# Expert weights loaded by halves of the partitions: two transfers of 256 KB for each one of 512 KB

## What was changed

Each transfer of an expert's weights is issued as two, one for partitions 0 to 63 and one for partitions 64 to 127, 256 KB each. Both raise the same semaphore, so that it rises by 32 for each part, and ScalarE waits for both. Units before the experts are loaded as they were. The function `landed` gives the value to wait for: a buffer first counts 16 for each earlier unit that it held, then 32 for each unit of an expert.

```diff
+        def landed(n, e):
+
+            if n < U_MOE and e is None:
+                return 16 * (n // RAW + 1)
+            dense = len(range(n % RAW, U_MOE, RAW))
+            return val(16 * dense + 32 * (n // RAW + 1 - dense), 32 * FFN_UNITS // RAW, e)
+
         def act_split(act, n, e=None):
             s = n % SPLIT
             if n >= SPLIT:
                 act.wait_ge(sem("w_used"), val(n - SPLIT + 1, FFN_UNITS, e))
             for part, cols in enumerate(unit_parts(n)):
-                act.wait_ge(sem(f"raw_landed{n % RAW}_{part}"), val(16 * (n // RAW + 1), 16 * FFN_UNITS // RAW, e))
+                act.wait_ge(sem(f"raw_landed{n % RAW}_{part}"), landed(n, e))
                 nc.scalar.copy(w_hi[:, s, cols], raw[:, n % RAW, cols]).then_inc(sem("w_hi_ready"), 1)
...
                     dst = raw[:, n % RAW, cols].rearrange("p (k n) -> p k n", k=nk)
-                    sp.dma_start(dst, src).then_inc(sem(f"raw_landed{n % RAW}_{part}"), 16)
+                    if n < U_MOE:
+                        sp.dma_start(dst, src).then_inc(sem(f"raw_landed{n % RAW}_{part}"), 16)
+                        continue
+                    for p0 in (0, P // 2):
+                        rows_ = slice(p0, p0 + P // 2)
+                        sp.dma_start(dst[rows_], src[rows_]).then_inc(sem(f"raw_landed{n % RAW}_{part}"), 16)
```

## The computation

```python
def _swiglu(h, w_gate, w_up, w_down):
    return (jax.nn.silu(h @ w_gate) * (h @ w_up)) @ w_down

def _moe(h, router_w, router_b, exp_gate, exp_up, exp_down):
    logits = (h @ router_w).astype(jnp.float32) + router_b.astype(jnp.float32)
    top_val, top_idx = lax.top_k(logits, TOP_K)
    wts = jax.nn.softmax(top_val, axis=-1)
    combine = jnp.sum(jax.nn.one_hot(top_idx, N_EXPERTS, dtype=jnp.float32) * wts[..., None], axis=-2)
    ...
    for e in range(N_EXPERTS):
        y = y + combine[..., e:e + 1] * _swiglu(h, exp_gate[e], exp_up[e], exp_down[e])
    return y
```

## The kernel as it stood

| What | Value |
|---|---|
| median of the runs | 1841.0 us |
| the profiled execution's own time | 1840.1 us |
| its span in the trace | 1838.2 us |
| mean granted clock of TensorE | 0.961 |
| TensorE busy | 1678.1 us, 91% |
| VectorE busy | 1247.9 us, 68% |
| ScalarE busy | 991.5 us, 54% |
| moved by DMA | 436.59 MB, mean 238 GB/s |
| transfers into `raw` from the experts' gate, up and down weights | 176 each, 512.0 KB each |
| their median time from issue to landing | 5.7, 5.7 and 5.2 us |

### One profiled run, no edit

The page is one execution under the profiler, slowest core; times in us unless marked ns, Lnnn a source line. Parts: engine busy times, 40 slices in busy tenths (PEclk is TensorE's granted clock), DMA queues, the critical chain, the costliest instruction groups (busy, mean ns, idle before and its releaser), DMA issues.

```text
span 1838.2 us, 20709 instructions
## 1 busy us (share of the span) xinstructions
PE 1678.1 (91%) x7867; PEld 1386.1 (75%) x7867; DVE 1247.9 (68%) x1518; ACT 991.5 (54%) x1322; POOL 88.7 (5%) x100
## 2 busy tenths in 40 slices
PE   6879989899999979998799998999999989999990
PEld 4767767788778758997687776878887878788780
DVE  5565356755453456766554456989988978998886
ACT  5753354343332342444443435778777767787770
POOL 0003300110000000000000000000000000000003
PEclk8989999999999989999799999999999999999995
DMA  8643235396454335655255557999999999999983
GB/s 310 203 138 116 69 130 165 99 316 247 140 177 138 106 100 168 199 183 183 96 183 180 163 186 269 373 363 376 378 375 370 376 333 356 370 379 375 378 320 114
DMA packets 205244, 436.59 MB, mean 238 GB/s; under 512 B 13391, under 2 KB 46778, under 8 KB 205114
## 3 DMA queue, kind: packets, MB, share of 16 engines
q1 hardware_dynamic: 195050, 398.20, 61.7%
q0 software_dynamic: 8368, 30.42, 4.9%
q10 hardware_dynamic: 1696, 6.29, 0.9%
HBM read 426.59 MB, written 20.86 MB: 243 GB/s over the span
## 4 chain that ended last, share of the span: by engine, by line
PE 73%; DVE 9%; DMA 7%; ACT 5%; issue 4%; POOL 1%; SPq 0%; ACTq 0%; DVEq 0%; POOLq 0%
PE ps L517 22%; PE ps L519 21%; PE ps L518 21%; DVE w_lo L436 5%; DMA raw<-in_exp_gate 3%; ACT w_hi L430 2%; DMA raw<-in_exp_up 2%; PE ps L1164 1%; PE ps L702 1%; PE ps L703 1%; ACT hf L1427 1%; DMA raw<-in_w_mod 1%; PE ps L931 1%; PE ps L730 1%; DVE prod_exp L2165 0%
## 5 line engine op out<-in xcount | busy, mean ns | idle before, releaser
L436 DVE TENSOR_TENSOR w_lo<-raw,w_hi 128x1024 fp32r<-128x1024 f32 (+1 forms) x760 | 893.5, 1217 | 247.3 <-ACT w_hi L430 240.6
L430 ACT CAST w_hi<-raw 128x1024 fp32r<-128x1024 f32 (+1 forms) x760 | 767.4, 1047 | 391.3 <-PE ps L519 269.7
L517 PE MATMUL ps<-w_hi,gT_hi 128*128 128x512 f32 x792 | 317.5, 401 | 19.3 <-DVE w_lo L436 9.2
L519 PE MATMUL ps<-w_hi,gT_lo 128*128 128x512 f32 x792 | 311.6, 393 | 0.0
L518 PE MATMUL ps<-w_lo,gT_hi 128*128 128x512 f32 x792 | 311.1, 393 | 0.0
L517 PE MATMUL ps<-w_hi,prodT_hi 128*128 128x512 f32 x528 | 211.5, 401 | 8.8 <-DVE prod_dense L2165 5.2
L519 PE MATMUL ps<-w_hi,prodT_lo 128*128 128x512 f32 x528 | 207.2, 392 | 0.0
L518 PE MATMUL ps<-w_lo,prodT_hi 128*128 128x512 f32 x528 | 206.8, 392 | 0.0
L517 PEld LDWEIGHTS ps<-w_hi,gT_hi 128*128 128x128 f32 x792 | 150.4, 190 | 53.6 <-issue 11.7
L519 PEld LDWEIGHTS ps<-w_hi,gT_lo 128*128 128x128 f32 x792 | 150.3, 190 | 32.4
L518 PEld LDWEIGHTS ps<-w_lo,gT_hi 128*128 128x128 f32 x792 | 150.5, 190 | 29.5
(11 more groups left out here) (357 smaller groups left out, 1843.7 us busy)
## 6 DMA issues: line engine op xcount, KB each, us to landing
raw<-in_exp_gate SPq DMA_DIRECT2D x176, 512.0 KB, 5.7
raw<-in_exp_up SPq DMA_DIRECT2D x176, 512.0 KB, 5.7
raw<-in_exp_down SPq DMA_DIRECT2D x176, 512.0 KB, 5.2
raw<-in_w_mod SPq DMA_DIRECT2D x96, 512.0 KB, 4.8
y_rows<-in_exp_up POOLq DMA_DIRECT2D x8, 1536.0 KB, 28.8
raw<-in_w_in_conv SPq DMA_DIRECT2D x24, 512.0 KB, 6.3
raw<-in_ffn_gate SPq DMA_DIRECT2D x22, 512.0 KB, 5.2
raw<-in_ffn_up SPq DMA_DIRECT2D x22, 512.0 KB, 5.9
```

The costliest lines, as they stand in the source:

```text
L430: nc.scalar.copy(w_hi[:, s, cols], raw[:, n % RAW, cols]).then_inc(sem("w_hi_ready"), 1)
L436: nc.vector.tensor_tensor(w_lo[:, s, cols], raw[:, n % RAW, cols], w_hi[:, s, cols].bitcast(F32), ALU.subtract).then_inc(sem("w_ready"), 1)
L517: nc.tensor.matmul(out, a[0], b[0], start=start, stop=False)
L519: return nc.tensor.matmul(out, a[1], b[0], start=False, stop=stop)
```

## Forecast, written ahead of the run

After 1100 us TensorE and DMA were taken to bound the kernel almost equally. At half rate 250 MB take 1,266 us, not 680: +590 us at most; two thirds, +390 us, on 1841 us gave 2230 us, range 1850 to 2430.

## Measured

The kernel takes 2171.4 us (median of four runs, 2138.5 to 2175.1) in place of 1840.5 us. The profiled execution took 2175.1 us, its span is 2173.3 us. The forecast was 2230 us, range 1850 to 2430.

What follows compares the result with a forecast made beforehand.

Steps and rivals of the forecast that it cites:

- a slower DMA would be paid at once: Expert stage, mostly after 1100 us: TensorE and DMA are bound almost equally, so a slower DMA becomes the bound at once.
- SyncE's long wait for a free buffer was no slack: Weight queue: the 335.7 us in which SyncE waits for a free buffer are a queue kept full, not slack.
- the bytes and data packets stay the same: Expert weights, 528 transfers of 512 KB: the change leaves their bytes and data packets as they were.
- The size of the loss: Expert stage: +390 us as likeliest; no row has a large 64-partition transfer, so this size was called weak.
- The upper bound: From 1100 us: about 250 MB at 198 GB/s, half of 395, takes 1,266 us in place of 680, +590 us at most.
- two thirds of it: Expert stage: share of the +590 us taken as likeliest, +390 us, since engines may drift apart.
- engines out of step use both halves at once: Expert weight transfers: engines that drift apart by one half transfer would write both SBUF halves at once, so less is lost.
- the forecast's estimate from the ceiling: Expert stage: the Trainium skill's 218 GB/s ceiling for partitions 0 to 63 would give +467 us.
- The strongest case that the forecast made against itself: Expert weights: queued transfers overlap, both halves written at once, rate near 370 GB/s, time stays 1841 us; chance of same 0.08.

## Looking back

### Why the prediction was right, and where a term was off

The forecast was slower by 390 us, 2230 us with a range of 1850 to 2430; the kernel took 2171.4 us in place of 1840.5, 331 us more.

**The main cause** is the destination of each transfer. A transfer goes into partitions 0 to 63 and the next into 64 to 127, and with such destinations the 16 DMA engines get less done while they are just as occupied: 243 GB/s at a share of 1.07 from 1250 to 1400 us, where transfers over all 128 partitions had 374 at 1.02. The kernel moves 242 MB of the experts' stage in 1000 us and not in 670, and these 330 us are nearly all of the difference. With the writes spread over even and odd partitions, everything else as in the change (64 partitions, 256 KB, the same reads), the kernel took 1848.9 us; with the reads spread over even and odd rows and the writes left in halves it took 2156.7 us (2105 to 2177).

**That a slower DMA would be paid at once** was right. Before, from 1250 to 1400 us, TensorE was busy for 149.11 of 150 us with a DMA share of 1.02, and there was no reserve to hide behind. The loads run three buffers ahead at most, so a rate that stays low uses up that lead and it does not come back. The counterpart is the first expert, which asks for less. These windows, 950 to 1100 us, are of the kernel before (first line) and of the kernel after (in the second fence); the last two columns are DMA share and GB/s.

```profile
950.00:1100.00 150.00, 144.35 (x645) 118.47 (x644) 72.68 (x84) 60.92 (x80) 1.04 (x1) 0.98 0.56 179
```

```profile
950.00:1100.00 150.00, 144.35 (x652) 118.55 (x651) 73.39 (x84) 62.54 (x82) 1.04 (x1) 0.99 0.76 180
```

TensorE's busy time is the same to 0.01 us and the rate within 1 GB/s; what rises is the DMA share, from 0.56 to 0.76. The same transfers are harmless at 180 GB/s and cost 330 us where the kernel before used up to 375.

**That SyncE's long wait for a free buffer was no slack** was right. SyncE, which issues the transfers, waited 335.7 us of 450 (1250 to 1700 us) before the change, and that time did not hide the loss. It still waits 193.9 us; the rest of it went into more and longer issues, not into faster loading. A wait for buffers says that the queue is full, not that the queue is fast enough.

**That the bytes and data packets stay the same** was right, with 398.24 MB in the weight queue where it was 398.20, and 8,448 more packets that are all under 512 B. The doubled count of transfers, which the sum put at nothing without a word, does cost nothing that shows: with two transfers of 256 KB over all 128 partitions the kernel took 1844.4 us, a ratio of 1.000. Transfers over 64 partitions that lie in both halves left 8 to 12 us.

**The size of the loss** was the weak term and was somewhat too large. The upper bound let 250 MB after 1100 us pass at half of the best slice of before (half of 395, or 198 GB/s) in place of taking 680 us, +590 us; two thirds of it were forecast, and 331, or 56%, were paid. The forecast stands for 234 GB/s (250 MB in 680 + 390 us); the trace has 242.66 MB in 1000 us, 243 GB/s, 23% over the half. No row stood behind the two thirds, so that the forecast came within 60 us is in part luck. Nor is it shown that a half carries just half of the rate: from 1250 to 1700 us no slice of the change is under 231 GB/s, and none under 220 in the two kernels with twice as long runs into one half.

**That engines out of step use both halves at once** was the reason for taking less than the full loss. It is supported, and half of it is measured. The trace holds the times of the semaphore's steps, 16 for each transfer. The 32 steps of one 512 KB part, from 1250 to 1700 us, are spread over 5.5 us in the change (median of 204 parts, 3.3 to 8.1), where the part itself takes 2.2 us at 243 GB/s; with even and odd partitions they are spread over 2.4 us. The last step of a part, which ends with its upper half, comes 3.4 us (median, never under 1.0) after the first step of the next part, which begins with its lower half. A transfer of 256 KB takes 1.1 us at this rate, so the work on the queue is out of step by about three transfers, and low and high ones are under way together. That this is what lifts the rate above that of one half is inferred: no view here tells which half an engine writes at a time.

What the runs show besides is that order matters with count, size and landing order held: when the second part of a unit takes its upper half first, so that a run into one half is 512 KB and not 256 KB, the kernel takes 2213.0 us and not 2171.4. With both lower halves before both upper ones it took 2234.1 us. But the rate of that last kernel had been expected at 200 to 225 GB/s and was 240, against 249 in the same stretch of the change. Doubling the run takes back little, and how much a half alone would carry in this kernel stays open: it may be well above 198 GB/s, with little left to the overlap. No kernel was tried that loads one half alone.

The Trainium skill, "SBUF — State Buffer", section "Door 1: The DMA port swizzle (why `[64,N]` ≈ `[32,N]`)", gives partitions 0 to 63 eight of the 16 ports with a ceiling of about 218 GB/s, and picks the half by bit 6 of the partition number. The runs agree in kind: even and odd partitions each hold both values of that bit, and keep 360 to 365 GB/s from 1250 to 1400 us. In size they were milder: the forecast's estimate from the ceiling, worked out for the same 250 MB, was +467 us, and 331 were measured. The same page, section "Can I just issue two DMAs to hit both halves?", has two transfers serialize at +6% over one, and says that only a transfer over all 128 partitions reaches all ports. The measurements differ: many alternating 256 KB transfers kept 243 GB/s, which is 11% over the page's 218 (another base than the page's single transfer), and transfers over 64 even and 64 odd partitions lost only 0.4 to 0.6% of the kernel's time.

The strongest case that the forecast made against itself, that queued transfers would overlap so fully that the rate stays near 370 GB/s, did not come true: the rate was 243.

### What to carry to other kernels

Cut a transfer into SBUF within the partitions (by columns, or by blocks of rows that lie side by side in a partition), not by partitions: here that cut cost nothing, and the cut into partition halves lengthened the kernel by 17 to 18%. If it must be cut by partitions, let each piece hold partitions of both halves, as even and odd ones do; that cost 0.4 to 0.6%. How much it costs depends on the rate that the stage wants, so read the DMA rate beside the DMA share in the window, since a share near 1 says only that the engines are occupied.

### What the hardware showed that was not expected

An issue (the time in which SyncE starts a transfer) over 64 partitions took longer on SyncE than one over 128 with twice the bytes: 0.61 us (median, gate weights) in the change and with even and odd partitions, 0.37 us for the 512 KB transfer of before, and 0.43 us for 256 KB over 128 partitions. With even and odd partitions, where the DMA keeps its rate, it left SyncE only 55.3 us of waiting in 450 (1250 to 1700 us), so four such issues for each 1 MB nearly fill it.

The runs spread more when the halves are written in turn: 2105 to 2177 us for the kernel with the reads spread, 2139 to 2175 for the change itself, and 2197 to 2246 and 2218 to 2261 for the two with longer runs (four runs each), against 1837 to 1849 for 13 runs of the kernel before. Why is not shown.
